# Expert up weights held by matrix: one set is all features of w1, the other all features of w3

## The chip, the cores and the metric

The kernel runs on one core of a Trainium2 chip. The core has a matrix engine (TensorE, "PE"; its loads of the stationary operand are listed as "PEld"), a vector engine (DVE), a scalar engine (ACT), GpSimd (POOL) and SyncE (SP), and 16 DMA engines that bring data from device memory into the on-chip memory. SP and POOL issue DMAs, each on a queue of its own. The metric is the device time of one execution in microseconds (us). Three runs of the kernel before gave 1681.54, 1677.64 and 1676.25 us, a median of 1677.64.

## What is computed

Two blocks of a network over 256 tokens of width 1024, in float32. The change lies in the first block's mixture of experts: each token chooses 2 of 32 experts, and an expert is a gated two-layer network with a hidden width of 256.

```python
def hier_moe(h, w_rg, b_rg, w_re, b_re, w1, w3, w2):
    t = h.reshape(B * L, D)                      # 256 tokens, D = 1024
    ...                                          # gate: 2 experts of 32 for each token
    for gi in range(N_EXPERT_GROUPS):
        sl = slice(gi * EXPERTS_PER_GROUP, (gi + 1) * EXPERTS_PER_GROUP)
        hid = jax.nn.silu(jnp.einsum('td,edf->tef', t, w1[sl])) * jnp.einsum('td,edf->tef', t, w3[sl])
        out = out + jnp.einsum('tef,efd->td', hid * gate[:, gi, :, None], w2[sl])
```

`w1` and `w3` of one expert are 1024 x 256 each, `w2` is 256 x 1024: 1 MiB each.

## The kernel before

The expert stage works in 12 rounds (`ROUNDS`). A round has four windows (`ROUND`), each with up to 32 slots (`WIN`) for tokens of one expert, so that a round fills the 128 partitions. Round 0 takes experts 0 to 3. The 11 later rounds take their experts from a table, `later_ids`, which the router makes during the run. An entry of the table also says whether the window's weights have to be loaded at all: a window that keeps the expert of the round before skips its loads (`cond=needed`).

The weights of a round lie in three sets. `set_a` and `set_b` hold the up weights, `set_c` holds w2. `set_a` and the first half of `set_c` lie in the tile `ring`, `set_b` and the second half of `set_c` in the tile `far`, and every set has one copy. Of the 1024 features, a partition holds 8 (`KT`) of each matrix. `set_a` holds features 0 to 3 of a partition for w1 and w3, four windows each, `set_b` holds features 4 to 7. One load brings half an expert's matrix: 128 rows of 4 KB.

On PE a round q goes like this:

- `up(q, 0)`, line 2075 on `ring`: 4 features x 4 windows = 16 products of 512 columns (256 of w1 beside 256 of w3), each on 32 columns of the matrix engine, so that four windows stand beside each other. In float32 each product is two weight loads and two matmul records in the trace, so 32 records.
- `gather(q + 1)`, line 2060: picks the next round's tokens (32 records). ACT (line 2136) copies its first half to `xg`, DVE (line 2182) its second half. `xg` is a part of the tile that the trace calls `hT`.
- `up(q, 1)`, line 2075 on `far`: the other 4 features, adding to the same sums in PSUM.
- `combine` of round q - 1 (line 2091) around `turn(q)` (line 2084), which turns the hidden values that ACT (silu, line 2143) and DVE (line 2193) made.
- `down(q)`, line 2107: the products with w2.

`arrive` makes PE wait for a set. The loads of round q + 1 are issued when a set is free: `set_a` after `up(q, 0)` (semaphore `half_up`), `set_b` after `up(q, 1)` (`up_done`), `set_c` after `down(q)` (`d_done`). `ask` (lines 2017 to 2034) writes that order for both queues: SP loads w1 of all four windows and POOL loads w3 of all four (line 1795); of w2, SP loads windows 0 and 1 and POOL windows 2 and 3 (line 1801). For round 0 SP alone loads all sets with six transfers of 2 MiB, during the routing (`load_first`).

`up(q, 0)` waits for the ACT copy of `xg` (`g_moved_a`) and `up(q, 1)` for the DVE copy (`g_moved_v`), since half 0 reads the first four features only:

```python
                                    pe.wait_ge(g_moved_a, q + 1)
                                else:
                                    pe.wait_ge(g_moved_v, q + 1)
```

After the stage, SP loads the panels of the second block into `ring`, once `up` of the last round has freed it, and PE goes on with the context of the second block (lines 2231 and 2240).

Of the kernel before, what the change touches and what calls it, by code (L numbers as in the profile page):

```python
# [15 lines left out]
KT = D // P  # L16
# [16 lines left out]
D_EXPERT = 256  # L33
# [4 lines left out]
ROUND = P // WIN  # L38
# [136 lines left out]
def build(nc, w, out, const_dram):  # L175

    _, parts, (small, ffn_end) = shape_constants()
    with ExitStack() as whole:
# [22 lines left out]
        ps = whole.enter_context(nc.psum_tensor("ps", [P, 8, 512], F32))  # L201
# [51 lines left out]
        w1 = w["expert_w1"][0].rearrange("e (p kt) f -> p e (kt f)", p=P)  # L253
        w3 = w["expert_w3"][0].rearrange("e (p kt) f -> p e (kt f)", p=P)
# [128 lines left out]
        with ExitStack() as first:  # L383
# [17 lines left out]
            with ExitStack() as scope:  # L401
# [10 lines left out]
                c_in, x_in, ctx_in, consts_in, rows_in = (ssem(n) for n in ("c_in", "x_in", "ctx_in", "consts_in", "rows_in"))  # L412
# [1335 lines left out]
            with ExitStack() as ffn:  # L1748
# [12 lines left out]
                part = SET // ROUND  # L1761
                set_a, set_b = near[:, SET // 2:], far[:, 0:SET]
                set_c = lambda g: (near[:, 0:SET // 2], far[:, SET:])[g // 2][:, g % 2 * part:(g % 2 + 1) * part]
                by_window = lambda a: a.rearrange("p (g w k f) -> p g w k f", g=ROUND, w=2, f=D_EXPERT)
                msem = stage_sems(ffn, "moe_set_")
                a_in, b_in, c_in = msem("a_in"), msem("b_in"), msem("c_in")
                sp_in, pool_in = ([msem(f"{who}_{n}l_in") for n in "abc"] for who in ("sp", "pool"))
                ids_turned, ids_ready = msem("ids_turned"), msem("ids_ready")
                HALF_ROWS = KT // 2 * D_EXPERT

                def arrive(pe, q, k):
                    if q == 0:
                        pe.wait_ge((a_in, b_in, c_in)[k], 32)
                        return
                    for done in (sp_in, pool_in):
                        pe.wait_ge(done[k], 16 * q * (ROUND, ROUND, ROUND // 2)[k])

                up_rows = lambda half: slice(half * HALF_ROWS, (half + 1) * HALF_ROWS)  # L1780
                up_set = lambda half: (set_a, set_b)[half].rearrange("p (g w n) -> p g w n", g=ROUND, w=2)
# [21 lines left out]
                with ExitStack() as scope:  # L1803
# [6 lines left out]
                    windows, own, off, start = (row32(n) for n in ("windows", "own", "off", "start"))  # L1810
# [187 lines left out]
                with ExitStack() as scope:  # L1998
# [8 lines left out]
                    xg = hTx[:, :, :].rearrange("p k t -> p (k t)").rearrange("p (b k s) -> p b k s", b=2, k=KT)  # L2007
# [6 lines left out]
                    U_BANK, G_BANK, T_BANK, D_BANK = 4, 5, 7, 5  # L2014
                    window = lambda g: slice(g * WIN, (g + 1) * WIN)
# [1 line left out]


                    with nc.Block() as block:
                        def ask(eng, j, groups, done):  # L2020
                            for q in range(1, N):
                                ids = []
                                for g in range(ROUND):
                                    spot = g * LATER + q - 1
                                    needed = eng.value_load(later_ids[0:1, 0, spot:spot + 1], min_val=0, max_val=1)
                                    e = eng.value_load(later_ids[0:1, 1, spot:spot + 1], min_val=0, max_val=N_EXPERTS - 1)
                                    ids.append((e, needed > 0))
                                eng.wait_ge(half_up, q)
                                load_up(eng, 0, j, ids, done)
                                eng.wait_ge(up_done, q)  # L2030
                                load_up(eng, 1, j, ids, done)
                                eng.wait_ge(d_done, 2 * q)
                                load_down(eng, groups, ids, done)

                        @block.sync
                        def _(sp):
                            sp.wait_ge(ids_ready, 1)
                            ask(sp, 0, range(0, 2), sp_in)
                            sp.wait_ge(half_up, N)
                            assert ab_in[0] % RING == 1  # L2040
                            stream.issue(sp, ab_in[0] + 2)

                        @block.gpsimd
                        def _(pool):
                            pool.wait_ge(ids_ready, 1)
                            ask(pool, 1, range(2, 4), pool_in)
                            pool.dma_start(cs[:, :, :], w["ctx_2"][0].rearrange("(t p) d -> p t d", p=P)).then_inc(ctx_in, 16)

                        @block.tensor
                        def _(pe):  # L2050
# [13 lines left out]
                            def up(q, half):  # L2064
                                arrive(pe, q, half)
                                if half == 0:
                                    if q:
                                        pe.wait_ge(hid_done, q)
                                    pe.wait_ge(g_moved_a, q + 1)
                                else:  # L2070
                                    pe.wait_ge(g_moved_v, q + 1)
                                weights = by_window((set_a, set_b)[half])
                                for k in range(KT // 2):
                                    for g in range(ROUND):
                                        ins = pe.matmul(ps[window(g), U_BANK].rearrange("p (w f) -> p w f", w=2), xg[:, q % 2, half * KT // 2 + k, window(g)], weights[:, g, :, k],  # L2075
                                                        start=(half == 0 and k == 0), stop=(half == 1 and k == KT // 2 - 1))
                                ins.then_inc((half_up, up_done)[half], 1)

                            def turn(q):
# [1245 lines left out]
```

## Time and profile before

| | |
|---|---|
| median of three runs | 1677.64 us (1676.25 to 1681.54) |
| the profiled execution | 1677.95 us, of which the span of instructions is 1676.3 us |
| PE busy in the span | 1520.8 us (91%) |
| DVE, ACT, POOL busy | 807.0, 385.2, 181.3 us |
| DMA, whole span | 267.94 MB, 160 GB/s in the mean |
| expert rounds, first `up` to last `up(q, 0)` | about 728.8 to 950.8 us of the span |

The span is the time from the first instruction to the last; the execution's own time has 1.65 us more around it. A matmul's duration in a row runs to the end of its result, and matmuls overlap, so a group's busy time is smaller than count times mean. "PEclk" is the share of full clock that PE was granted. "DMA share" is the mean busy share of the 16 DMA engines; since packets overlap a little it can be over 1.

### The profile page before, as it was taken

Reading aid. Unit: us, or ns where it says so; the run is one execution under the profiler, and the core shown is the slowest. Engines: PE = TensorE matmul, PEld = TensorE weight load, DVE = VectorE, ACT = ScalarE, POOL = GpSimd, SP = SyncE. Lnnn points to the kernel's source line nnn. Section 1 sums busy time; section 2 is a strip of 40 time slices with the busy share of each in tenths; the row PEclk is TensorE's granted clock in tenths of the full one; section 3 lists DMA queues with packets and bytes.
Section 4 is the critical chain, followed back from the end, with each engine's and each line's share of the span. In section 5 each row is a group of like instructions: output and inputs, shape, how many; then the busy total and the mean of one; then the engine's idle time right before and its main releaser. Section 6 shows DMA issues by size and latency. Waiting matters only on the chain. (4 is left out here: it accounts for less than half of the span.)

```text
span 1676.3 us, 20401 instructions
## 1 busy us (share of the span) xinstructions
PE 1520.8 (91%) x7641; PEld 893.4 (53%) x7641; DVE 807.0 (48%) x1545; ACT 385.2 (23%) x737; POOL 181.3 (11%) x249
## 2 busy tenths in 40 slices
PE   4999978799999998888999889998898999999977
PEld 2777757389744444443444344443444466656663
DVE  2344546745546468633211152574744144575553
ACT  3222227133211100110000021002520235532230
POOL 0000005000000000011111100002520002213330
PEclk9799988859999999789999999999999999999998
DMA  9422001430487687579999964426022120121120
GB/s 349 125 62 91 1 1 26 119 93 5 150 310 269 244 303 269 217 297 407 393 370 404 406 219 143 158 76 201 1 76 100 44 98 10 51 101 50 52 76 25
DMA packets 130224, 267.94 MB, mean 160 GB/s; under 512 B 29864, under 2 KB 40392, under 8 KB 125515
## 3 DMA queue, kind: packets, MB, share of 16 engines
q1 hardware_dynamic: 120208, 224.71, 38.4%
q0 software_dynamic: 9920, 41.95, 6.4%
q8 instruction: 61, 1.00, 0.2%
q14 instruction: 35, 0.29, 0.1%
HBM read 312.78 MB, written 4.19 MB: 189 GB/s over the span
## 5 line engine op out<-in xcount | busy, mean ns | idle before, releaser
L2927 PE MATMUL ps<-hT,ring 128*128 128x512 f32 x256 | 113.2, 599 | 3.4 <-PEq L2834 3.0
L1531 PE MATMUL ps<-ring,hT 128*128 128x512 f32 x256 | 113.5, 601 | 2.1 <-PEq L191 2.0
L340 DVE SCALAR_TENSOR_TENSOR ada_acc<-ring,cact,ada_acc 128x512 f32<-128x512 f32 x154 | 104.1, 745 | 0.5
L645 PE MATMUL ps<-hT,ring 128*128 128x256 f32 x384 | 90.6, 391 | 5.3 <-PEq L191 5.3
L2562 PE MATMUL ps<-hT,ring 128*128 128x512 f32 x208 | 90.4, 592 | 0.0
L645 PEld LDWEIGHTS ps<-hT,ring 128*128 128x128 f32 x384 | 74.4, 196 | 19.5 <-issue 8.0
L2927 PEld LDWEIGHTS ps<-hT,ring 128*128 128x128 f32 x256 | 48.5, 193 | 62.1 <-issue 62.1
L1531 PEld LDWEIGHTS ps<-ring,hT 128*128 128x128 f32 x256 | 48.6, 192 | 61.7 <-issue 61.6
L2193 DVE TENSOR_TENSOR hid<-silu,ps 128x256 f32<-128x256 f32 x12 | 5.0, 421 | 148.0 <-ACT silu L2143 148.0
L2562 PEld LDWEIGHTS ps<-hT,ring 128*128 128x128 f32 x208 | 39.5, 190 | 48.5 <-issue 48.3
L736 DVE SCALAR_TENSOR_TENSOR conv<-xpad,taps,conv 128x512 f32<-128x512 f32 (+1 forms) x96 | 63.6, 663 | 3.4
L645 PE MATMUL ps<-hTc,ring 128*128 128x256 f32 x256 | 59.5, 385 | 0.3 <-issue 0.3
L2075 PE MATMUL ps<-ring,hT 128*32 128x512 f32 x384 | 47.0, 633 | 11.2 <-DMA ring<-in_expert_w 7.2
L2921 PE MATMUL ps<-ring,hT 128*128 128x512 f32 x128 | 56.3, 593 | 0.3 <-issue 0.3
L645 PEld LDWEIGHTS ps<-hTc,ring 128*128 128x128 f32 x256 | 47.3, 190 | 15.9 <-ACT xpad L670 5.8
L2991 DVE TENSOR_SCALAR cbT<-ps 128x512 f32<-128x512 f32 x16 | 11.1, 692 | 91.9 <-ACT ckT L2968 91.9
L2075 PE MATMUL ps<-far,hT 128*32 128x512 f32 x384 | 45.2, 612 | 7.8 <-DMA far<-in_expert_w 4.5
L2060 PEld LDWEIGHTS ps<-pick,hT 128*128 128x128 f32 x384 | 46.5, 202 | 10.4 <-issue 9.2
L2553 PE MATMUL ps<-hT,ring 128*64 128x512 f32 (+1 forms) x256 | 48.8, 540 | 1.1 <-PEq L191 1.1
L2060 PE MATMUL ps<-pick,hT 128*128 128x128 f32 x384 | 48.8, 288 | 1.0 <-DVE pick L2164 1.0
L2091 PE MATMUL ps<-y,back 128*128 128x512 f32 x96 | 46.3, 606 | 0.0
L2828 POOL TENSOR_SCALAR up<-up,softmax_rows 128x256 f32<-128x256 f32 (+1 forms) x32 | 39.7, 1243 | 52.7 <-DVE softmax_rows L2769 52.4
(551 smaller groups left out, 2693.6 us busy)
## 6 DMA issues: line engine op xcount, KB each, us to landing
ring<-in_w_in SPq DMA_DIRECT2D x16, 2048.0 KB, 11.1
ring<-in_ada_w SPq DMA_DIRECT2D x12, 2048.0 KB, 9.7
ring<-in_w_ada SPq DMA_DIRECT2D x12, 2048.0 KB, 8.9
ring<-in_expert_w SPq DMA_DIRECT2D x44, 512.0 KB
ring<-in_expert_w POOLq DMA_DIRECT2D x44, 512.0 KB
far<-in_expert_w SPq DMA_DIRECT2D x44, 512.0 KB
far<-in_expert_w POOLq DMA_DIRECT2D x44, 512.0 KB
ring<-in_expert_w SPq DMA_DIRECT2D x22, 1024.0 KB
```

Of the source, the lines that this page charges most:

```text
L340: ins = dve.scalar_tensor_tensor(out=part, in0=slot[:, kt], scalar=c[:, kt:kt + 1], in1=part, op0=ALU.mult, op1=ALU.add)
L645: ins = pe.matmul(ps[:, j % BANKS, s * L:(s + 1) * L], slot[:, kt, (j % 4) * P:(j % 4 + 1) * P], (hTc, hTx)[s][:, kt], start=(kt == 0), st ...
L736: ins = dve.scalar_tensor_tensor(out=acc, in0=src[:, :, c:c + L], scalar=taps[:, j, c:c + 1], in1=acc, op0=ALU.mult, op1=ALU.add)
L1531: ins = pe.matmul(ps[:, 2 + i % BANKS], hTx[:, kt, t * P:(t + 1) * P], stream.slot(n)[:, kt], start=(kt == 0), stop=(kt == KT - 1))
L2060: ins = pe.matmul(ps[:, G_BANK + half, kt % 4 * P:(kt % 4 + 1) * P], h2[:, t, kt * P:(kt + 1) * P], pick[:, q % 2, t], start=(t == 0), sto ...
L2075: ins = pe.matmul(ps[window(g), U_BANK].rearrange("p (w f) -> p w f", w=2), xg[:, q % 2, half * KT // 2 + k, window(g)], weights[:, g, :, ...
L2091: ins = pe.matmul(ps[:, 2 * t + half], back[:, q % 2, t * P:(t + 1) * P], y[:, q % 2, half * PANEL:(half + 1) * PANEL], start=(q == 0), st ...
L2553: ins = pe.matmul(bank[g * A_DIM:(g + 1) * A_DIM, tokens], slot[:, kt, at:at + A_DIM], hT[:, kt, tokens], start=(kt == 0), stop=(kt == KT ...
L2562: ins = pe.matmul(bank, slot[:, kt, c0:c0 + P], hT[:, kt], start=(kt == 0), stop=(kt == KT - 1))
L2828: pool.tensor_scalar(s, s, small_t[:, i, 4:5], None, ALU.mult).then_inc(scaled, 1)
L2921: ins = pe.matmul(bank, hT[:, kt, j % 4 * P:(j % 4 + 1) * P], slot[:, kt], **edge)
L2927: ins = pe.matmul(bank, slot[:, kt, j % 4 * P:(j % 4 + 1) * P], hT[:, kt], **edge)
```

## The change

`set_a` now holds all eight features of w1 for the four windows, `set_b` all eight of w3. A load brings a whole matrix of an expert: 128 rows of 8 KB. SP loads windows 0 and 1 of both matrices, POOL windows 2 and 3, as both do for w2. `up(q, 0)` multiplies all features with w1, `up(q, 1)` all features with w3, in products of 256 columns into one half of the PSUM bank each; a half has 32 products in place of 16. `up(q, 0)` now waits for both copies of `xg`. In `load_first` the four transfers of up weights become two of 4 MiB. What frees a set, and when, is written as before.

```diff
-                by_window = lambda a: a.rearrange("p (g w k f) -> p g w k f", g=ROUND, w=2, f=D_EXPERT)
+                by_window = lambda a: a.rearrange("p (g k f) -> p g k f", g=ROUND, f=D_EXPERT)
...
                     for done in (sp_in, pool_in):
-                        pe.wait_ge(done[k], 16 * q * (ROUND, ROUND, ROUND // 2)[k])
+                        pe.wait_ge(done[k], 16 * q * ROUND // 2)
...
-                    for half in range(2):
-                        for j, src in enumerate((w1, w3)):
-                            sp.dma_start(up_set(half)[:, :, j], src[:, 0:ROUND, up_rows(half)]).then_inc((a_in, b_in)[half], 16)
+                    for j, src in enumerate((w1, w3)):
+                        sp.dma_start(up_set(j), src[:, 0:ROUND]).then_inc((a_in, b_in)[j], 16)
...
-                def load_up(eng, half, j, ids, done):
+                def load_up(eng, j, groups, ids, done):
 
-                    for g in range(ROUND):
+                    for g in groups:
                         e, needed = ids[g]
-                        eng.dma_start(up_set(half)[:, g, j], (w1, w3)[j][:, e, up_rows(half)], cond=needed).then_inc(done[half], 16)
+                        eng.dma_start(up_set(j)[:, g], (w1, w3)[j][:, e], cond=needed).then_inc(done[j], 16)
...
                                     pe.wait_ge(g_moved_a, q + 1)
-                                else:
                                     pe.wait_ge(g_moved_v, q + 1)
                                 weights = by_window((set_a, set_b)[half])
-                                for k in range(KT // 2):
+                                for k in range(KT):
                                     for g in range(ROUND):
-                                        ins = pe.matmul(ps[window(g), U_BANK].rearrange("p (w f) -> p w f", w=2), xg[:, q % 2, half * KT // 2 + k, window(g)], weights[:, g, :, k],
-                                                        start=(half == 0 and k == 0), stop=(half == 1 and k == KT // 2 - 1))
+                                        ins = pe.matmul(ps[window(g), U_BANK, half * D_EXPERT:(half + 1) * D_EXPERT], xg[:, q % 2, k, window(g)], weights[:, g, k],
+                                                        start=(k == 0), stop=(k == KT - 1))
```

On PE, one round of the program before: `up(q, 0)`, the gather, `up(q, 1)`, the combines around the turn, and the start of `down`. `ring` and `far` are the tiles with the weights.

```order
L2075 MATMUL ps<-ring,hT 32x512 x16
L2060 MATMUL ps<-pick,hT 128x128 x16
L2075 MATMUL ps<-far,hT 32x512 x16
L2091 MATMUL ps<-y,back 128x512 x2
L2084 MATMUL ps<-consts,hid 128x128 x2
L2091 MATMUL ps<-y,back 128x512 x2
```

The same round of the changed program:

```order
L2071 MATMUL ps<-ring,hT 32x256 x32
L2057 MATMUL ps<-pick,hT 128x128 x16
L2071 MATMUL ps<-far,hT 32x256 x32
L2087 MATMUL ps<-y,back 128x512 x2
L2080 MATMUL ps<-consts,hid 128x128 x2
L2087 MATMUL ps<-y,back 128x512 x2
```

The places are the same; each half has twice the products, of half the columns.

On SP, the loads of one round before (POOL has the same, with w3 in place of w1 and its own two windows of w2). A row "ISA" works out an address; sizes are partitions x elements of 4 bytes.

```order
L1795 ISA
L1795 DMA ring<-in_expert_w 128x1024
L1795 ISA
L1795 DMA ring<-in_expert_w 128x1024
L1795 ISA
L1795 DMA ring<-in_expert_w 128x1024
L1795 ISA
L1795 DMA ring<-in_expert_w 128x1024
L1795 ISA
L1795 DMA far<-in_expert_w 128x1024
...
L1801 DMA ring<-in_expert_w 128x2048 x2
```

The loads of one round on SP in the changed program:

```order
L1792 ISA
L1792 DMA ring<-in_expert_w 128x2048
L1792 ISA
L1792 DMA ring<-in_expert_w 128x2048
L1792 DMA far<-in_expert_w 128x2048 x2
L1798 DMA ring<-in_expert_w 128x2048 x2
```

Eight loads of up weights on this queue became four of twice the size, and the second set's addresses need no instruction of their own.

## Rows read from the trace of the kernel before

**Rows 1.** The page's second part: the span in 40 slices.

```profile
PE   4999978799999998888999889998898999999977
PEclk9799988859999999789999999999999999999998
DMA  9422001430487687579999964426022120121120
```

**Rows 2.** Busy time by stretch, in the expert stage.

```profile
core 0: us, PE busy (x) PEld busy (x) DVE busy (x) ACT busy (x) POOL busy (x), PEclk, DMA share, GB/s
728.80:950.80 222.00, 202.54 (x1511) 90.46 (x1510) 51.43 (x105) 20.00 (x44) 35.42 (x108) 0.98 0.98 384
740.00:790.00 50.00, 42.40 (x310) 18.36 (x310) 18.14 (x33) 5.31 (x12) 7.93 (x24) 0.97 1.02 410
790.00:803.00 13.00, 11.57 (x101) 5.78 (x98) 0.69 (x1) 0.12 (x1) 2.12 (x6) 1.00 0.96 349
835.00:861.00 26.00, 26.00 (x204) 13.01 (x204) 4.09 (x10) 2.43 (x6) 4.36 (x14) 1.00 0.94 336
861.00:910.00 49.00, 43.73 (x305) 18.86 (x307) 10.80 (x26) 4.30 (x11) 8.01 (x24) 0.97 1.02 412
```

**Rows 3.** Groups by line, 728.8 to 973.3 us (busy, mean ns, idle before).

```profile
line engine op names shapes xcount | busy us, mean ns | idle before us <-releasers
L2075 PE MATMUL ps<-ring,hT 128*32 128x512 f32 x384 | 47.0, 633 | 11.2 <-DMA ring<-in_expert_w 7.2 <-issue 3.8
...
L2075 PE MATMUL ps<-far,hT 128*32 128x512 f32 x384 | 45.2, 612 | 7.8 <-DMA far<-in_expert_w 4.5 <-issue 3.3
L2107 PE MATMUL ps<-ring,hidT 128*32 128x512 f32 x192 | 43.5, 595 | 2.0 <-DMA ring<-in_expert_w 1.5 <-issue 0.5
```

**Rows 4.** Timeline of PE, round 3 and the start of round 4 (start, us).

```profile
791.84 3.64 PE L2075 MATMUL ps<-ring,hT 128*32 128x512 f32 x32 [1.43 <-DMA ring<-in_expert_w]
795.41 3.84 PE L2060 MATMUL ps<-pick,hT 128*128 128x128 f32 x32
799.17 3.64 PE L2075 MATMUL ps<-far,hT 128*32 128x512 f32 x32
802.75 1.98 PE L2091 MATMUL ps<-y,back 128*128 128x512 f32 x4
...
810.06 3.62 PE L2075 MATMUL ps<-ring,hT 128*32 128x512 f32 x32
```

**Rows 5.** Line 2075 alone by stretch: two halves of different rounds.

```profile
core 0: us, PE busy (x) PEld busy (x), PEclk, DMA share, GB/s
...
747.00:754.00 7.00, 5.34 (x32) 1.59 (x32) 0.76 1.02 414
769.00:774.00 5.00, 3.64 (x32) 0.94 (x32) 1.00 1.05 402
```

**Rows 6.** DMA packets, 732 to 960 us (the rounds' loads).

```profile
DMA packets 20399, 89.06 MB, mean 391 GB/s; under 512 B 2239, under 2 KB 2239, under 8 KB 16793
```

**Rows 7.** DMA packets, 696 to 712 us (round 0's up weights, 4 KB rows).

```profile
DMA packets 1658, 6.59 MB, mean 412 GB/s; under 512 B 48, under 2 KB 48, under 8 KB 1658
## 3 DMA queue, kind: packets, MB, share of 16 engines
q1 hardware_dynamic: 1658, 6.59, 102.5%
```

**Rows 8.** DMA packets, 716 to 722 us (round 0's w2, 8 KB rows).

```profile
DMA packets 327, 2.55 MB, mean 425 GB/s; under 512 B 16, under 2 KB 16, under 8 KB 16
...
q1 hardware_dynamic: 327, 2.55, 101.9%
```

**Rows 9.** Timeline of POOL: one set's issues, in a round with two and one with three loads.

```profile
835.26 0.04 POOL L1795 DMA_DIRECT2D ring<-in_expert_w  x1 [4.71 <-PE ps L2075]
836.11 0.53 POOL L1795 DMA_DIRECT2D ring<-in_expert_w  x1 [0.80 <-issue]
...
855.31 0.53 POOL L1795 DMA_DIRECT2D ring<-in_expert_w  x1 [4.90 <-issue]
856.04 0.53 POOL L1795 DMA_DIRECT2D ring<-in_expert_w  x1 [0.20 <-issue]
856.77 0.53 POOL L1795 DMA_DIRECT2D ring<-in_expert_w  x1 [0.20 <-issue]
```

**Rows 10.** Timeline at the stage's start: PE, ACT and DVE.

```profile
722.30 6.58 PE L2060 MATMUL ps<-pick,hT 128*128 128x128 f32 x32 [1.00 <-DVE pick L2164]
...
728.81 3.64 PE L2075 MATMUL ps<-ring,hT 128*32 128x512 f32 x32
...
728.92 0.69 DVE L2182 COPY hT<-ps 128x512 f32<-128x512 f32 x1 [5.36 <-PE ps L2060]
```

**Rows 11.** Groups by line and shape, whole span: small products elsewhere in the kernel.

```profile
L2553 PE MATMUL ps<-hT,ring 128*64 128x512 f32 x192 | 41.8, 593 | 0.0
L2724 PE MATMUL ps<-weights,va 128*64 128x128 f32 x192 | 14.0, 281 | 7.0 <-ACT weights L2814 7.0
L2553 PE MATMUL ps<-hT,ring 128*64 128x256 f32 x64 | 7.1, 380 | 1.1 <-PEq L191 1.1
L1131 PE MATMUL ps<-xs,nt 32*32 32x32 f32 x64 | 1.4, 192 | 0.0
```

More of the change, by code:

```diff
@@ L1768, in build @@
                 ids_turned, ids_ready = msem("ids_turned"), msem("ids_ready")
-                HALF_ROWS = KT // 2 * D_EXPERT
                 def arrive(pe, q, k):
                     if q == 0:
-                        pe.wait_ge((a_in, b_in, c_in)[k], 32)
+                        pe.wait_ge(*((a_in, 16), (b_in, 16), (c_in, 32))[k])
                         return
                     for done in (sp_in, pool_in):
-                        pe.wait_ge(done[k], 16 * q * (ROUND, ROUND, ROUND // 2)[k])
-                up_rows = lambda half: slice(half * HALF_ROWS, (half + 1) * HALF_ROWS)
-                up_set = lambda half: (set_a, set_b)[half].rearrange("p (g w n) -> p g w n", g=ROUND, w=2)
+                        pe.wait_ge(done[k], 16 * q * ROUND // 2)
+                up_set = lambda j: (set_a, set_b)[j].rearrange("p (g n) -> p g n", g=ROUND)
                 def load_first(sp):
-                    for half in range(2):
-                        for j, src in enumerate((w1, w3)):
-                            sp.dma_start(up_set(half)[:, :, j], src[:, 0:ROUND, up_rows(half)]).then_inc((a_in, b_in)[half], 16)
+                    for j, src in enumerate((w1, w3)):
+                        sp.dma_start(up_set(j), src[:, 0:ROUND]).then_inc((a_in, b_in)[j], 16)
                     for j, dst in enumerate((near[:, 0:SET // 2], far[:, SET:])):
                         sp.dma_start(dst.rearrange("p (g n) -> p g n", g=2), w2[:, 2 * j:2 * j + 2]).then_inc(c_in, 16)
-                def load_up(eng, half, j, ids, done):
-                    for g in range(ROUND):
+                def load_up(eng, j, groups, ids, done):
+                    for g in groups:
                         e, needed = ids[g]
-                        eng.dma_start(up_set(half)[:, g, j], (w1, w3)[j][:, e, up_rows(half)], cond=needed).then_inc(done[half], 16)
+                        eng.dma_start(up_set(j)[:, g], (w1, w3)[j][:, e], cond=needed).then_inc(done[j], 16)
                 def load_down(eng, groups, ids, done):
@@ L2019, in build, with ask @@
                     with nc.Block() as block:
-                        def ask(eng, j, groups, done):
+                        def ask(eng, groups, done):
                             for q in range(1, N):
@@ L2028, in ask @@
                                 eng.wait_ge(half_up, q)
-                                load_up(eng, 0, j, ids, done)
+                                load_up(eng, 0, groups, ids, done)
                                 eng.wait_ge(up_done, q)
-                                load_up(eng, 1, j, ids, done)
+                                load_up(eng, 1, groups, ids, done)
                                 eng.wait_ge(d_done, 2 * q)
@@ L2037, in _ @@
                             sp.wait_ge(ids_ready, 1)
-                            ask(sp, 0, range(0, 2), sp_in)
+                            ask(sp, range(0, 2), sp_in)
                             sp.wait_ge(half_up, N)
@@ L2045, in _ @@
                             pool.wait_ge(ids_ready, 1)
-                            ask(pool, 1, range(2, 4), pool_in)
+                            ask(pool, range(2, 4), pool_in)
                             pool.dma_start(cs[:, :, :], w["ctx_2"][0].rearrange("(t p) d -> p t d", p=P)).then_inc(ctx_in, 16)
```

## The prediction

> **What bounds the kernel now.** I read the page's 40 slices first [rows 1]. The change touches one stage, and there, in slices 18 to 22, the DMA row stands at 9 while PE is at 8 or 9: two engines compete for being the bound. The stretches of the stage show it closer [rows 2]: over 222.0 us DMA engines are busy to 0.98 and PE for 202.54 us. So PE has about 20 us to lose, and the groups by line say what it waits for [rows 3]: 11.2 us before `up` on `ring`, 7.8 before `up` on `far`, 2.0 before `down`, together 21.0 us, and what ended these waits is mostly a DMA of expert weights. That is the most that faster transfers can bring in waiting. A round without a wait of note takes 18.2 us (from 791.84 to 810.06, [rows 4]): that is PE's own floor, 11 x 18.2 = 200 of the 222.
>
> How much do the rounds load? In 732 to 960 us there are 16,793 - 2,239 = 14,554 packets of more than 2 KB and less than 8 KB [rows 6]. One up transfer is 128 rows of 4 KB, and 14,554 / 128 = 113.7, of which 112 = 4 x 28 fit the pattern of a round (a little is left for the panels after the stage). So 28 of 44 windows load, each with four up transfers and one of w2. A set with three loads and one with two are in [rows 9], where a skipped one takes 0.04 us and a real one 0.53; six rounds of three and five of two make 28. A round of three moves 9.44 MB, at 412 GB/s 22.9 us, over PE's 18.2; a round of two moves 6.29 MB, 15.3 us, under it. So rounds of three are DMA's and rounds of two PE's, with a backlog that carries from one to the next. The stretches agree: 740 to 790 and 861 to 910 run at 410 and 412 GB/s with PE waiting, while in 835 to 861 PE is busy for 26.00 of 26.00 us and DMA falls to 336.
>
> **The transfers.** Up rows become 8 KB in place of 4 KB. Both sizes stand in the trace under the same conditions, one queue, nothing else: 4 KB rows run at 412 GB/s [rows 7], 8 KB rows at 425 [rows 8], with the engines at 1.02 in both. In the second, 311 of 327 packets are not under 8 KB, so a whole row goes as one packet. The up bytes of the rounds are 28 x 2 x 1.0486 = 58.7 MB: 142.5 us at 412 and 138.2 at 425, which is **-4.3 us** of DMA time, if the backlog hands what rounds of two gain to rounds of three; 6/11 of the rounds alone, with 18 of the 28 loads, would keep 2.8 of it. The bounds: nothing, since 740 to 790, where a third of the bytes already has 8 KB rows, is no faster (410) than 4 KB rows alone; and at most some 9 us, if the lean stretches (349 and 336 GB/s in 13 and 26 us) came up to 412 as well, which is 13 x 63/412 + 26 x 76/412 = 6.8 us of DMA time, of which those where PE never waits (4.8) come only as a lead for the next rounds. I take 4.3, the pair of rows that differs in the row size alone. Half as many issues on both queues (POOL: 0.53 us and a gap of 0.20 each, so up to four in 2.7 us [rows 9]) cost or bring nothing on the path, since the engines are at 1.02 with a backlog; where the queue has run dry the first issue counts, and it stays.
>
> **The products.** A half has 64 records of 256 columns in place of 32 of 512: the same columns. Two products beside each other take 2 x 41.8/192 = 435 ns at 512 columns and 2 x 7.1/64 = 222 ns at 256 [rows 11], so 444 against 435 for the same columns, 9 ns more in 435. A half has 8 steps of 512 columns in 3.64 us, so at most 8 x 9 = 0.07 us more, less its shorter tail; 24 halves make up to 1.7 us of PE, of which what falls into PE-paced rounds counts. I take **+0.4**. Nearest row on the other side: 192 records of 128 columns, two beside each other, take 73 ns each where columns alone by the 256 row would be 55; at 73 a half would take 4.7 us, 1.1 more, which I hold for the range, since 256 columns stand nearer to the 256 row. Sixty-four records as such are no limit: 64 of 32 columns run in 1.4 us, 22 ns each.
>
> Here the Trainium skill speaks against the change ("TensorE: Matmul & The Clock Gate", section "Wait — 56ns, not 53.3ns?"): with hardware decode off the sequencer needs about 62 ns for each MATMUL, whatever its size. By that rule 64 would take an estimated 4.0 us, 0.3 more in each half and some 8 us in all. The 22 ns of line 1131 say that it doesn't hold in this program, so it has no part in the sum.
>
> **The added wait.** `up(q, 0)` now also waits for the DVE copy. In rounds 1 to 11 that copy is long done, as the `down` ahead of it already waits for it. In round 0 it is not: PE starts at 728.81 and the copy ends at 728.92 + 0.69 = 729.61 [rows 10]. Behind it stand all of PE's work and, through `half_up`, the issue of the first loads of both queues, so both bounds move by **+0.8**.
>
> **The split of queues.** Before, SP had w1 and POOL w3 of every window; now SP has windows 0 and 1, POOL 2 and 3. Of a round of three loads one queue then has two and the other one. The bytes are the same and so is the sum of both queues, but a set is ready only with its slower part. Bounds: 0, if the lighter queue has nothing behind its part; 2.5 us for each set, if it always has (2.10 MB at half of 412 is 10.2 us, the whole set of 3.15 MB at 412 is 7.6). I take **+0.5**, near zero, since what the lighter queue brings early is the next set of the same round, which PE then doesn't wait for.
>
> **The sum**: -4.3 + 0.4 + 0.8 + 0.5 = -2.6 us on the profiled execution's own 1677.95 us (its span is 1676.3): 1675.3 us. That execution lies 0.3 above the median of the three runs, so the gain on the median is 0.14%. What PE waits for next is the same: the sets of the rounds of three.
>
> **Rivals.**
>
> *The bursts get better too.* Some waits cost twice: after a wait `up` ran at a granted clock of 0.76 (part of it at the lower level, 1.2 GHz) and took 5.34 us in place of 3.64 [rows 5]. If half as many transfers also mend the lean stretches and shorter waits avoid two such restarts (2 x 1.7), some 5 us come on top: 1670.3 us. For it speaks that 349 and 336 GB/s lie where queues refill; against it that PE doesn't wait in the longer of them. The skill's page "DMA: Bandwidth & Descriptors" (section "Rules for kernel authors") asks for 1 MiB and more in a DMA, which the up loads now reach; but the rounds run at 410 GB/s with half of that already [rows 2].
>
> *The heavy queue comes last (slower).* The place is SP's two loads of each set in the six rounds of three; it decides from the point where POOL always has a later set queued and takes half the engines. If each such round loses 2.5 us once and nothing comes back, +15 less 2.6: 1690 us. Against it: DMA engines never idle by it, and DMA's total paces those rounds.
>
> *Small products pace PE (slower).* With 1.1 us more in each half, rounds of two (PE's) get 2.2 longer, five times, and round 0 as well: +13.2 on the sum, 1688.5 us.
>
> *The rows are not what counts.* If packets of 8 KB bring nothing next to a second queue: 1677.95 + 0.4 + 0.8 + 0.5 = 1679.7 us.
>
> **How the numbers follow.** Chances: forecast 0.61, better bursts 0.20, heavy queue 0.08, small products 0.03, no gain from rows 0.08. What a measurement of this kernel can tell from no change is about 0.3%, 5.0 us, so 1672.6 to 1682.7 counts as the same. Faster by more: 0.19 of the better bursts and 0.07 of the forecast's own spread (its upper gain of 4.3 and a restart less), 0.26. Slower by more: the two slow rivals and a little, 0.11. The same: 0.63. The range of 8 in 10 reaches down to the better bursts and a little beyond, 1668.5, and up past the case without a gain to 1682.0; it leaves out most of the slow rivals and the far end of the fast one.
>
> **What would show it.** Right: up packets of 8 KB, about 7,200 in place of 14,500; the saturated stretches at some 420 GB/s in place of 410; a half of `up` at 3.6 us; the first `up` near 729.6; waits before line 2075's successor a few us under 19.0. Wrong: `up` of 4 us and more; SP's part of a set landing long after POOL's while PE waits; the rate unchanged; or waits that vanish as a whole, with DMA no longer at 0.98.

## The result and the profile after

The median of 11 runs is 1662.28 us (1657.47 to 1670.65), and of 11 runs of the kernel before, beside them, 1675.47 us (1670.41 to 1681.54). The ratio is 0.9923, with a 95% interval of 0.9906 to 0.9941: 13 us less. A second comparison, below, gives 0.9953 (0.9929 to 0.9976), 8 us less. The profiled execution took 1662.74 us, its span is 1661.1.

The 40 slices of the changed kernel, against [rows 1]:

```profile
PE   4999978799999998788999989998897999999977
PEclk9799988769999999999999999999999999999988
DMA  9423001430487687589999955235022120121120
```

The expert stage is in slices 17 to 22 here (counted from 0). DMA stands at 9 in five slices as before, but they now lie between an 8 and a 5, where they lay between a 7 and a 6: the full part begins and ends a little earlier. And the lower granted clock in slices 7 and 8 has another shape, 300 us ahead of any line that the change touches. Both come back below. First the stage, by stretch (against [rows 2]; the first row is the whole of it, from the first `up` to the end of the last combine):

```profile
core 0: us, PE busy (x) PEld busy (x) DVE busy (x) ACT busy (x) POOL busy (x), PEclk, DMA share, GB/s
720.60:955.30 234.70, 220.22 (x2392) 121.38 (x2392) 53.64 (x109) 21.37 (x47) 18.51 (x67) 0.99 0.97 397
732.00:782.00 50.00, 44.42 (x470) 23.80 (x474) 18.84 (x34) 5.15 (x12) 4.22 (x16) 0.97 1.01 416
782.00:800.00 18.00, 18.00 (x206) 10.19 (x198) 6.42 (x12) 1.82 (x4) 1.59 (x6) 1.00 1.01 419
800.00:830.00 30.00, 28.79 (x344) 17.36 (x333) 4.12 (x10) 2.46 (x6) 2.54 (x10) 1.00 1.00 411
830.00:850.00 20.00, 20.00 (x209) 11.17 (x208) 5.62 (x13) 2.33 (x6) 1.75 (x7) 1.00 0.89 347
850.00:900.00 50.00, 45.16 (x480) 23.65 (x482) 9.74 (x24) 4.32 (x10) 3.72 (x14) 0.97 1.00 414
```

The same stage of the kernel before, by the same view:

```profile
728.80:973.30 244.50, 222.50 (x1625) 96.52 (x1624) 54.32 (x110) 21.34 (x47) 36.66 (x111) 0.98 0.98 383
```

It is 9.8 us shorter (244.5 to 234.7). The bytes are the same (244.5 us x 383 GB/s = 93.6 MB and 234.7 x 397 = 93.2), so the mean rate has risen by 14 GB/s. But the stretches in which DMA runs full rose by 6 and 2 only (410 to 416, 412 to 414): most of the rise is in what was lean. Where there were 13 us at 349 and 26 at 336, only 20 us at 347 are left. PE was idle for 22.0 us of the stage (244.50 less 222.50) and is now for 14.5.

What it waits for, by line (against [rows 3]; `up` is now line 2071, `down` 2103):

```profile
line engine op names shapes xcount | busy us, mean ns | idle before us <-releasers
...
L2071 PE MATMUL ps<-ring,hT 128*32 128x256 f32 x768 | 45.3, 389 | 8.6 <-DMA ring<-in_expert_w 7.8 <-DVE hT L2178 0.9
L2103 PE MATMUL ps<-ring,hidT 128*32 128x512 f32 x192 | 45.2, 614 | 5.7 <-DMA ring<-in_expert_w 5.2 <-issue 0.5
L2103 PE MATMUL ps<-far,hidT 128*32 128x512 f32 x192 | 45.2, 615 | 0.0
L2071 PE MATMUL ps<-far,hT 128*32 128x256 f32 x768 | 43.9, 380 | 0.0
```

The waits ahead of `up` went from 19.0 us to 8.6, and 3.7 came back ahead of `down` (2.0 to 5.7): here a set that came sooner made the next one the late one. A start at the lower clock has moved too: of the rounds' stretches of 3.4 us at the lower level the first lay in `up` (at 748.6 us) and now lies in `down` (at 754.9). `down`, 43.5 us a tile before, is 45.2, and `up` fell from 47.0 and 45.2 to 45.3 and 43.9.

The start of the stage, on PE and DVE, and the packets of the rounds' loads (against [rows 10] and [rows 6]):

```profile
start us, us, engine line op out<-in xcount [idle before <-releaser]
...
714.55 5.17 PE L2057 MATMUL ps<-pick,hT 128*128 128x128 f32 x32 [1.00 <-DVE pick L2160]
...
719.76 0.69 DVE L2178 COPY hT<-ps 128x512 f32<-128x512 f32 x1 [3.96 <-PE ps L2057]
...
720.60 3.66 PE L2071 MATMUL ps<-ring,hT 128*32 128x256 f32 x64 [0.88 <-DVE hT L2178]
```

```profile
DMA packets 13158, 91.06 MB, mean 403 GB/s; under 512 B 1360, under 2 KB 1360, under 8 KB 2380
```

A half of 64 records takes 3.66 us, against 3.64 of 32, and the added wait is 0.88 us. Of the up weights 28 x 2 x 128 = 7,168 packets of 8 KB have taken the place of 14,336 of 4 KB.

### The profile page after: what moved, and what is told of

Read it like the earlier page. It is cut to its first block and busy times, and to the rows that moved or that the text cites. A ratio compares the mean times of both kernels' runs of the same rounds, so it can differ in the third digit from the quotient of the medians.

```text
span 1661.1 us, 21626 instructions
## 1 busy us (share of the span) xinstructions
PE 1508.1 (91%) x8409; PEld 909.6 (55%) x8409; DVE 807.3 (49%) x1545; ACT 386.0 (23%) x737; POOL 163.4 (10%) x205
## 5 line engine op out<-in xcount | busy, mean ns | idle before, releaser
L645 PEld LDWEIGHTS ps<-hT,ring 128*128 128x128 f32 x384 | 74.5, 196 | 19.6 <-issue 8.0
L645 PEld LDWEIGHTS ps<-hTc,ring 128*128 128x128 f32 x256 | 47.3, 190 | 15.9 <-ACT xpad L670 5.8
L2987 DVE TENSOR_SCALAR cbT<-ps 128x512 f32<-128x512 f32 x16 | 11.1, 692 | 92.1 <-ACT ckT L2964 92.1
L2071 PE MATMUL ps<-ring,hT 128*32 128x256 f32 x768 | 45.3, 389 | 8.6 <-DMA ring<-in_expert_w 7.8
L2103 PE MATMUL ps<-ring,hidT 128*32 128x512 f32 x192 | 45.2, 614 | 5.7 <-DMA ring<-in_expert_w 5.2
L2103 PE MATMUL ps<-far,hidT 128*32 128x512 f32 x192 | 45.2, 615 | 0.0
## 6 DMA issues: line engine op xcount, KB each, us to landing
ring<-in_ada_w SPq DMA_DIRECT2D x12, 2048.0 KB, 10.4
```

Source lines behind the costliest of these rows:

```text
L645: ins = pe.matmul(ps[:, j % BANKS, s * L:(s + 1) * L], slot[:, kt, (j % 4) * P:(j % 4 + 1) * P], (hTc, hTx)[s][:, kt], start=(kt == 0), st ...
L2071: ins = pe.matmul(ps[window(g), U_BANK, half * D_EXPERT:(half + 1) * D_EXPERT], xg[:, q % 2, k, window(g)], weights[:, g, k], start=(k == ...
L2103: ins = pe.matmul(ps[window(g), D_BANK + half], hidT[:, f, window(g)], rows[:, f, half * PANEL:(half + 1) * PANEL], start=(f == 0), stop=( ...
```

## The experiments

Several profiles of one kernel differ by some us, so the lengths of stages below come from all of them, each a profiled execution's own records: when the first `up` starts, how long the rounds last (from there to the end of the last combine), and the rest. Where a kernel has several profiles, the mean stands, and the ends for the rounds.

| kernel (profiles) | rows of `up` | first `up` at | rounds | after them | span |
|---|---|---|---|---|---|
| before (5) | 4 KB | 726.7 | 243.6 (241.9 to 245.1) | 703.3 | 1673.6 |
| changed (4) | 8 KB | 724.8 | 237.6 (234.7 to 239.5) | 704.2 | 1666.5 |
| two transfers of 4 KB rows for each load, E1 (1) | 4 KB | 722.1 | 246.0 | 701.3 | 1669.4 |
| one transfer of 4 KB rows, E2 (1) | 4 KB | 720.0 | 240.8 | 700.9 | 1661.7 |
| even queues, E3 (1) | 8 KB | 719.4 | 238.3 | 701.2 | 1658.9 |
| even queues and a later wait, E4 (1) | 8 KB | 720.6 | 236.3 | 701.0 | 1657.9 |
| before with queues split by window, G1 (1) | 4 KB | 730.6 | 241.9 | 704.8 | 1677.4 |
| before with products of 256 columns, H1 (2) | 4 KB | 717.6 | 244.2 (243.8, 244.5) | 704.4 | 1666.0 |

### Rows or transfers

Both kernels were run once more, beside two that hold the up weights by matrix as the changed kernel does, but keep 4 KB rows. E1 splits each load in two:

```diff
-                eng.dma_start(up_set(j)[:, g], (w1, w3)[j][:, e], cond=needed).then_inc(done[j], 16)
+                for h in range(2):
+                    rows = slice(h * KT // 2 * D_EXPERT, (h + 1) * KT // 2 * D_EXPERT)
+                    eng.dma_start(up_set(j)[:, g, rows], (w1, w3)[j][:, e, rows], cond=needed).then_inc(done[j], 16)
```

E2 has one transfer for each load, whose rows lie apart in the set, so that each is still two packets of 4 KB:

```diff
-            by_window = lambda a: a.rearrange("p (g k f) -> p g k f", g=ROUND, f=D_EXPERT)
+            by_window = lambda a: a.rearrange("p (h g k f) -> p h g k f", h=2, g=ROUND, f=D_EXPERT)
-            up_set = lambda j: (set_a, set_b)[j].rearrange("p (g n) -> p g n", g=ROUND)
+            up_set = lambda j: (set_a, set_b)[j].rearrange("p (h g n) -> p g h n", h=2, g=ROUND)
```

> The kernel before, unchanged, for a second profile. If the expert rounds' length belongs to the program: 244.5 us from the first up to the end of the last combine, within 2 us, and PE idle before lines 2075 and 2107 about 21 us. If a part of the difference between the two profiles was chance of one execution: off by 3 us and more, in the rounds or ahead of them.

> The changed kernel, unchanged, for a second profile. If the rounds' length belongs to the program: 234.7 us within 2 us. What lies ahead of the rounds (720.6 us in the first profile, 728.8 before the change) has the same instructions in both programs, so it should scatter alike in all four profiles if it is chance.

> The changed kernel with each up load of 1 MiB made as two transfers of 128 rows of 4 KB (features 0 to 3, then 4 to 7 of the same matrix, same queue): sets, products and split of windows as after the change, row size and number of transfers as before it. Theory R, the row size sets the price of a byte in the expert rounds: back near the kernel before, 1672 to 1678 us, and the rounds (first up to the end of the last combine) at 242 to 246 us in place of 234.7. Theory N, the number of transfers: the same, 1672 to 1678. Theory S, the split of windows or the order of the sets made the gain: stays at 1660 to 1665 and 233 to 237.

> The changed kernel with one transfer of 1 MiB per up load as there, but its destination in two pieces, so that it goes as 256 packets of 4 KB in place of 128 of 8 KB (round 0 comes in four transfers of 2 MiB). Theory R, row size: 1672 to 1678 us, rounds at 242 to 246 us, mean rate in them some 390 GB/s. Theory N, number of transfers: stays at 1660 to 1665, rounds at 233 to 237. Theory S, split or order of sets: also 1660 to 1665.

Measured: before 1674.85 us and changed 1671.92, one run each; E1 1.0012 (0.9989 to 1.0036, median 1672.21 us) and E2 0.9969 (0.9943 to 0.9996, median 1667.39) against before. E1 has everything of the change except the rounds' 8 KB rows and halved number of transfers, and its rounds, 246.0 us in the one profile, are no shorter than before. So holding by matrix, the queues split by window, the products and the added wait bring nothing that shows in the rounds. E2's 240.8 lies between, and its median lies between what was expected with rows alone (1672 to 1678) and with the number of transfers alone (1660 to 1665). One profile doesn't tell it from either side, so the next four kernels take the question to a place where DMA alone decides.

### All windows load

In each of four kernels every one of the 44 windows after round 0 loads, needed or not (weights that a window holds already are loaded again), so that the queues never run dry:

```diff
-                        ids.append((e, needed > 0))
+                        ids.append((e, None))
```

> The kernel before with the condition taken off the loads: all 44 windows load in the 11 later rounds (a window that keeps its expert loads it again), so that DMA alone paces the rounds: 44 x 3 x 1.0486 = 138.4 MB. At 391 to 412 GB/s 336 to 354 us, and PE's wait grows to over 100 us. It is the base of the three runs beside it.

> The changed kernel with all 44 windows loading. Both queues then have two windows of every set, so nothing of the split's unevenness is left, and DMA paces all rounds. Theory R (row size): shorter rounds than the kernel before with all loads, by 8 us if rows cost what full stretches show (some 163 ns for a 4 KB packet against 314 for 8 KB), by 14 if the rounds' means hold (170 against 319). Theory N (number of transfers): also shorter. Theory S (split alone): the same within 3 us.

> By matrix, two transfers of 4 KB rows for each up load, all 44 windows loading. Theory R and theory N: as the kernel before with all loads, within 3 us. Theory S: as the changed kernel with all loads.

> By matrix, one transfer for each up load but in packets of 4 KB, all 44 windows loading. Theory R: as the kernel before with all loads. Theory N: as the changed kernel with all loads. Between them: both count.

One run each: 1788.37, 1778.42, 1788.00 and 1783.95 us; the rounds last 356.7, 348.3, 356.1 and 355.5 us. The middle of the rounds as one stretch, of before, changed, E1 and E2 with all loads:

```profile
745.00:1040.00 295.00, 211.62 (x1338) 89.27 (x1338) 42.97 (x90) 16.36 (x36) 50.29 (x96) 0.85 1.02 413
```

```profile
745.00:1040.00 295.00, 213.10 (x2004) 120.00 (x2008) 44.90 (x94) 17.61 (x39) 31.14 (x60) 0.86 1.01 421
```

```profile
745.00:1040.00 295.00, 211.68 (x1981) 119.63 (x1982) 43.11 (x91) 17.23 (x38) 50.37 (x96) 0.86 1.02 413
```

```profile
745.00:1040.00 295.00, 204.59 (x1948) 117.08 (x1948) 44.58 (x93) 17.59 (x39) 38.27 (x58) 0.87 1.02 413
```

The last column but one says that the DMA engines are full in all four, the last that three with 4 KB rows move 413 GB/s and the one with 8 KB rows 421. The third and fourth differ in the number of transfers (512 KB and 1 MiB each; the rows also lie otherwise in the set), and it makes no difference while the queues are full. The row does: 8.4 us of 356.7 between before and changed, and 7.2 between E2 and the changed kernel, which differ in the row alone. For the 28 windows that really load that is 8.4 x 28/44 = 5.3 us, or 7.2 x 28/44 = 4.6. The packet records say the same by size: 164 ns on average for 4 KB and 314 for 8 KB, so two small ones cost 14 ns more than a large one.

The Trainium skill's page "DMA: Bandwidth & Descriptors" (section "Rules for kernel authors") asks for 1 MiB or more in a DMA; here 512 KB were enough with a backlog, 413 GB/s either way. The same page of the Trainium skill, in its section "Why small descriptors are slow (HBM only)", speaks of a fixed overhead of some 3 cycles for each packet, with 32 bytes in a cycle; from that an estimate for 4 KB against 8 KB is 1.2% (131/128 against 259/256). The records show more, 328 against 314, some 4%.

### The queues, the wait, and both kernels timed again

E3 gives SP windows 0 and 1 of w1 but 0 and 3 of w3, and POOL the rest, so that no round of three loads puts two of both sets on one queue. E4 adds to E3 that `up(q, 0)` waits for the DVE copy only ahead of the feature tiles that it moves:

```diff
-                        load_up(eng, 1, groups, ids, done)
+                        load_up(eng, 1, w3_groups, ids, done)
...
-                ask(sp, range(0, 2), sp_in)
+                ask(sp, range(0, 2), (0, 3), sp_in)
-                ask(pool, range(2, 4), pool_in)
+                ask(pool, range(2, 4), (1, 2), pool_in)
```

```diff
-                            pe.wait_ge(g_moved_v, q + 1)
                             weights = by_window((set_a, set_b)[half])
                             for k in range(KT):
+                                if half == 0 and k == KT // 2:
+                                    pe.wait_ge(g_moved_v, q + 1)
```

> The changed kernel, unchanged, timed once more against the kernel before, beside the null run below. Theory R alone, with the price from the runs where all windows load (8.4 us less for 44 windows, so 5.3 for 28, less 0.9 for the wait in round 0): ratio 0.9974, 4 to 5 us faster. If the first comparison's 0.9923 holds for the program: 0.991 to 0.994, 10 to 15 us, and something beyond the price of the rows in full stretches is at work.

> The kernel before, unchanged, timed against itself: what the comparison shows where nothing differs. 1.000 within 0.003 if the interval tells the whole scatter; off by more if placement or chance of a set of runs adds to it.

> The changed kernel with the windows of w3 dealt otherwise: SP loads windows 0 and 3 of w3, POOL 1 and 2 (w1 and w2 as before), so that a round of three loads puts 5 of 9 transfers on SP in place of 6 of 9. If the uneven split costs what the prediction took (0.5 us) or nothing: no difference to the changed kernel that can be measured, rounds at 235 to 239 us. If the heavy queue comes last: 3 us and more faster than the changed kernel.

> As the run before, and PE waits for the DVE copy only ahead of feature 4 of the first half, not ahead of feature 0. The wait of round 0 (0.88 us in the changed kernel's profile) should be gone and the first set's load be issued as early as before the change: 0.9 us less than the run before, under what a comparison can tell, so read from the first up's start behind the gather and from the rounds' length.

Measured against before: the changed kernel 0.9953 (0.9929 to 0.9976, median 1663.60 us), the kernel before against itself 1.0020 (0.9995 to 1.0044), E3 0.9955 (0.9934 to 0.9975), E4 0.9935 (0.9908 to 0.9961, 1661.36 us). The changed kernel's 0.9953 lies between the two cases that were expected, 0.9974 for the rows with full queues alone and 0.991 to 0.994. Even queues are worth nothing that shows: E3's rounds, 238.3 us, lie among the changed kernel's. In E4's profile the wait ahead of the first `up` is gone, as expected (nothing in place of 0.88 us). E4 has the lowest median of these, but its interval holds 0.9953 as well: no version is shown to beat the changed kernel. The comparison of before with itself, 0.2% off 1, says how far a ratio can be trusted.

### The split alone

G1 is the kernel before with its loads handed out as in the changed one: each queue loads both matrices of two windows.

```diff
-            def load_up(eng, half, j, ids, done):
-                for g in range(ROUND):
+            def load_up(eng, half, groups, ids, done):
+                for g in groups:
                     e, needed = ids[g]
-                    eng.dma_start(up_set(half)[:, g, j], (w1, w3)[j][:, e, up_rows(half)], cond=needed).then_inc(done[half], 16)
+                    for j in range(2):
+                        eng.dma_start(up_set(half)[:, g, j], (w1, w3)[j][:, e, up_rows(half)], cond=needed).then_inc(done[half], 16)
```

> The kernel before with only the split of windows changed: SP loads windows 0 and 1 of both matrices, POOL 2 and 3, in rows of 4 KB and as many transfers as before; sets and products as before. If the split brings nothing: ratio 1.000 within 0.003, rounds 242 to 246 us, and the wait ahead of round 1 either 2.4 us as before or gone as in all kernels by matrix. Of the stage far ahead of the experts (lines 1131 to 1209, 109.1 us in three of four profiles of the kernel before and 102.4 in all ten of the other kernels): 109 if it belongs to that program's instructions, as this kernel differs from it in a few loads only; 102 if chance.

> The kernel before once more, for its profile. If the longer stage of lines 1131 to 1209 belongs to this program: 109 us again. If chance at even odds: 102 as likely as 109. Rounds 242 to 245 us.

> The same once more: 109 us in lines 1131 to 1209 if it belongs to the program, rounds 242 to 245 us.

> The changed kernel once more: 102.4 us in lines 1131 to 1209 if the difference belongs to the programs, rounds 235 to 239 us.

G1: 1.0024 (0.9993 to 1.0055), rounds 241.9 us, inside the range of before. With the split, round 0 lasts 16.4 us in place of 18 to 19, as in the changed kernel; but round 1, which waits for the next set, then lasts 25.6 us in place of 22 to 23, and the total of the rounds stays within the range of before. The single runs: before 1668.86 and 1676.37, changed 1675.08. One execution of before and one of the changed kernel can thus stand in either order, though the medians don't.

These profiles showed where most of that scatter is. It is the stage of lines 1131 to 1209, some 336 to 445 us into the kernel, whose instructions are the same in all kernels. Two stretches of it, in the kernel before (the profile of [rows 1]), in another execution of it, and in the changed kernel:

```profile
340.00:364.00 24.00, 23.23 (x261) 21.63 (x261) 9.93 (x31) 8.64 (x18) 3.73 (x2) 0.50 0.34 112
364.00:380.00 16.00, 16.00 (x98) 14.86 (x97) 3.88 (x14) 2.34 (x4) 0.00 (x0) 0.50 0.16 25
```

```profile
340.00:364.00 24.00, 23.23 (x261) 21.63 (x259) 10.26 (x31) 8.54 (x18) 3.73 (x2) 0.50 0.35 112
364.00:380.00 16.00, 16.00 (x235) 14.88 (x235) 8.47 (x28) 4.94 (x11) 0.00 (x0) 1.00 0.16 26
```

```profile
340.00:364.00 24.00, 23.22 (x288) 21.36 (x283) 10.68 (x30) 10.25 (x22) 3.75 (x2) 0.50 0.40 129
364.00:380.00 16.00, 16.00 (x203) 15.05 (x203) 7.77 (x27) 4.60 (x10) 0.00 (x0) 0.94 0.16 26
```

The granted clock (the third number from the end) is 0.50, the lower level of 1.2 GHz, in the first stretch of all three. In the second, PE is busy throughout in all three, but gets 98 matmul records done at 0.50 and 203 or 235 at 0.94 and 1.00. From the first instruction of line 1131 to the last of line 1209 that makes 109 us or 102. Of the seven profiles with products of 512 columns five show the long form (0.50 to 0.53 in the second stretch), of the thirteen with products of 256 columns none (0.87 to 1.00).

### The products alone

So the last kernel changes nothing but the products: the loads, the sets and the queues are those of before, and all products but those of the first and last step of each sum (which keep 512 columns) are split in two.

```diff
+                                    if not (first or last):
+                                        for m in range(2):
+                                            for g in range(ROUND):
+                                                ins = pe.matmul(ps[window(g), U_BANK, m * D_EXPERT:(m + 1) * D_EXPERT], xg[:, q % 2, half * KT // 2 + k, window(g)],
+                                                                weights[:, g, m, k], start=False, stop=False)
```

> The kernel before with only the products made small: on its sets by half, all but the first and the last of a sum's 512-column products become two of 256 columns (one of w1, one of w3), 288 products more in the run; loads, rows and split as before. Rounds: 242 to 245 us, since 256-column steps cost what 512 do; 246 and more if small products pace PE. Lines 1131 to 1209, far ahead: 109 or 101.5 us as in the seven profiles by half if the loads or the sets of the other kernels made them 102.4; 102.4 if the number of PE's instructions behind that stage does. Ratio then 1.000, or 0.997 to 0.998.

> The same kernel for a second profile: the same length of lines 1131 to 1209 as in the run before if it belongs to the program, rounds 242 to 245 us.

H1: 0.9958 (0.9934 to 0.9981), 1667.60 us; the second run 1666.51. That is more than the 0.997 to 0.998 expected for the short form of that stage. Its rounds are those of before:

```profile
720.10:963.90 243.80, 219.54 (x2201) 115.89 (x2200) 54.29 (x110) 21.34 (x47) 36.65 (x111) 0.99 0.98 384
```

243.8 us at 384 GB/s, against 244.5 at 383. Yet the kernel is some 7 us faster (0.0042 of 1675), and the stage of line 1131 has the short form here:

```profile
340.00:364.00 24.00, 22.79 (x315) 21.09 (x315) 12.13 (x34) 10.73 (x24) 3.74 (x2) 0.50 0.46 143
364.00:380.00 16.00, 16.00 (x174) 15.09 (x173) 6.39 (x24) 4.72 (x9) 0.00 (x0) 0.89 0.17 27
```

The time comes from ahead of the rounds. Ten profiles with the small products (changed, E1 to E4, H1) against six without (before, G1), by the mean start of the same instruction: at 290 us nothing separates them (0.4 us); line 1131 starts 1.7 us later with them; the last instruction of line 1209 2.7 earlier; the first gather comes 6.0 earlier. The last 3 us build up bit by bit and scatter widely (the first gather between -8 and +6 us about its group's mean).

All three steps go with the granted clock. Time at the lower level, in the mean of the ten and of the six: 19.8 against 15.9 us from 290 to 335 us, 27.0 against 37.6 from there to 460 us, and 14.1 against 23.0 from there to the first gather. Taken together it runs from 49.3 to 86.4 us in the sixteen profiles, and the first gather starts later the more there is (a correlation of 0.92). An earlier place, where the two kinds of program part cleanly, lies ahead of the stage of line 1131: amid the products of line 997, from some 310 us on, PE waits for a load of the weights `in_w_in`. That wait lasts 9.0 to 9.3 us in all seven profiles with products of 512 columns and 9.7 to 10.1 in all thirteen with products of 256, though no edit touches this load. That the wait sets the clock's later course isn't shown.

For the changed kernel alone, four profiles against five of before, only 2.4 us are left at the first gather, with 64.7 us at the lower level from 290 us on against 74.5.

## Why the prediction was wrong

It said 1675.3 us, no change that can be measured, and the kernel is 8 to 13 us faster. In the four and five profiles the mean span fell by 7.1 us (1673.6 to 1666.5): the first `up` comes 1.9 us sooner, the rounds are 6.0 shorter, the rest 0.9 longer. The profiled pair that stands at the top is a lucky one, with 9.8 in the rounds and 8.2 ahead of them. So there are two misses. Of the first the place and the size are shown, but not how it divides between rows and transfers; of the second the place, but not the cause.

**The transfers: the term of -4.3 was mis-sized.** It priced the row from two stretches in which DMA runs full, 412 against 425 GB/s, and summed to 142.5 and 138.2 us. With a full backlog that price holds: 4.6 to 5.3 us, by the row and not by the number of transfers. But the rounds have lean stretches, and there small rows cost more. In the kernel before, 4 KB packets average 164 and 163 ns in the two full stretches of [rows 2] and 193 in both lean ones, 8 KB packets 312 to 314 and 331 to 333: two small ones in place of a large one cost some 14 ns more where DMA is full and some 54 where it is lean. Over the whole of the rounds the packet records average 170 ns for 4 KB (164 with a backlog) and 319 for 8 KB (314). That is 14,336 x 170/16 = 152 us of DMA time against 7,168 x 319/16 = 143, 9 less, of which 6.0 arrived at the end of the rounds. The 6.0 lies within the prediction's own bounds of 0 and some 9, though its sums don't give the 9: 4.3 and the 6.8 of the lean stretches are 11.1, and without the 4.8 that come only as a lead 6.3. The choice of the middle pair, "that differs in the row size alone", left out that this stage isn't one with a full backlog. The full stretches, which the prediction wanted at some 420 GB/s, came to 411 to 419.

**The rival "the bursts get better too"** was half right: the lean stretches did mend (383 to 397 GB/s over the stage). Its two spared restarts did not show: within the rounds the lower level lasts 6.1 us in the mean of before and 8.5 in that of the changed kernel, so the clock is not what shortened them. Whether the number of transfers, which the sum put at nothing, has a share in the lean stretches is open. All kernels with 8 KB rows have rounds of 234.7 to 239.5 us, but all of them have half the transfers too; all with 4 KB rows have 240.8 to 246.0, and the 240.8 is E2, with half the transfers. E1 and E2, with 246.0 and 240.8 us, have one profile each, and five profiles of before are 3.2 apart. The packet records point to a share: 4 KB packets average 166 ns in E2's rounds, and 169 to 172 in the nine profiles of before, E1, G1 and H1. How the 6.0 us divide between rows and transfers no run here settles.

**The products** were right within the rounds: 3.66 against 3.64 us a half, 24 x 0.02 = 0.5 us in all, where +0.4 was taken. The 62 ns or so for each MATMUL with hardware decode off, which the prediction quotes from the Trainium skill's page "TensorE: Matmul & The Clock Gate" (section "Wait — 56ns, not 53.3ns?") and by which it estimates 4.0 us for a half, do not show here: 3.66 us for 64 are 57 ns each, with 256 columns. **The added wait** was right in size, 0.88 where +0.8 was taken. That the first `up` would start near 729.6 was not: the time ahead of it changes by more, from one execution to the next, than the wait is long. **The split** of queues at +0.5 can't be told from nothing: G1's rounds are 1.7 us under the mean of before, and E3's 0.7 over that of the changed kernel. "The heavy queue comes last" (1690 us), "small products pace PE" (1688.5) and "the rows are not what counts" (1679.7) are out, by E3 and G1, by the 3.66 us, and by the four kernels with all loads.

**The second miss is that the sum looked at the rounds alone.** It took the other 1430 us as fixed. They are the same instructions, but not the same time: H1, whose rounds are as before, is faster by 0.2 to 0.7%. That part goes with the products of 256 columns, the very term that was costed at +0.4, and it shows as time at the lower clock ahead of the rounds (60.9 us in the mean against 76.4, from 290 us to the first gather), most plainly in the stage of line 1131. How much of the changed kernel's gain it is can't be said closely. Taking the 6.0 us of the rounds from its two comparisons leaves 7 and 2 us; H1 gives 7, while E1, which has the small products too, was no faster than before at all (its rounds took back 2.4). Why PE's instructions later in the program shift what happens 300 us ahead of them no run here tells. The slower load of `in_w_in`, which no edit touches, is one sign of it; the cause stays open.

## What to carry to other kernels

Price the size of a DMA's rows by the mean time of a packet in the stage itself: here two packets of 4 KB cost 14 ns more than one of 8 KB with a full backlog (2 x 164 - 314) and 21 in the real rounds (2 x 170 - 319), and the second is what the prediction missed there. Before a gain of half a per cent is put down to an edit, compare the length of the stages that the edit doesn't touch, in several profiles of each kernel; and where they differ, run the edit's parts alone, also the part that was costed at nothing. When the late set comes sooner, look at the next one in the same round: of 10.4 us that `up` waited less, 3.7 came back ahead of `down` (9.0 and 3.3 in the means of all profiles of both kernels).

## What the hardware showed that was not expected

Two packets of 4 KB take 328 ns and one of 8 KB 314, with all DMA engines full; the number of transfers into which the same rows are put (512 KB or 1 MiB each) made no difference there, 413 GB/s both. In stretches where DMA ran lean (349 and 336 GB/s) 4 KB packets took 193 ns on average.

The same instructions of PE, busy without a gap from 364 to 380 us, were granted 0.50 of the clock in some executions and 1.00 in others of one kernel, 7.6 us of difference for that stage (109.2 and 101.5 to 101.6 us). Which one an execution gets went with the products of a later stage: five of seven profiles were long with products of 512 columns, none of thirteen with 256. Why is open.
